# A hybrid decoder step: small products set beside the second mixer's chunks, and a 4 MB state copy issued elsewhere

## What was changed

The fourth, seventh and later chunks each get a small product beside them, in columns from 272 of the same banks: the prefix (j = 3), the sums of compressed keys and values (j = 6), their products (j = 8), and the key flips (j = 7, 9, 10, 11). ScalarE copies them out with the chunk. GpSimd no longer waits for the rows' store before the queries, the loads of the pages wait for the last query step, and the 4 MB copy is issued after four parts of the second feed-forward block.

```diff
 # pool_odd (GpSimd)
-            po.dma_start(win_s[0, :, 0:508].rearrange("b k r g d -> b k (r g d)"),
-                         state_win_kv[0, :, 4:512].rearrange("b k r g d -> b k (r g d)")).then_inc(stored, 16)
...
             po.dma_start(conv_s[0].rearrange("b j n -> (b j) n"), c_rows[0:2 * NB, 1]).then_inc(crow_stored, 16)
-            po.wait_ge(crow_stored, 32)
             pool_queries(po)
 # load_keys (SyncE)
-            for s, n in ((crow_stored, 32), (conv_ready, 2), (pre_ready, 1), (kc_ready, 1), (vc_ready, 1), (table_keys_in, 16)):
+            for s, n in ((step_done, STEP_Q + 2), (crow_stored, 32), (conv_ready, 2), (pre_ready, 1), (kc_ready, 1), (vc_ready, 1), (table_keys_in, 16)):
 # pe_odd (TensorE)
+            def beside(j):
+
+                b = 2 * ((j + 1) % 4)
+                if j == 3:
+                    pe.wait_ge(cm_in, 16 * 27)
+                    for c in range(2):
+                        mm = flip(pe, ps[:, b, HALF + 16 * c:HALF + 16 * c + 16], cs_rows[0:2 * NB, 128 * c:128 * c + 128])
+                elif j == 6:
+                    for kv in range(2):
+                        mm = compress(pe, b, HALF + 32 * kv, lambda p: kvtok[:, p, 128 * kv:128 * kv + 128], 4, kv, 32)
+                elif j == 8:
+                    pe.wait_ge(pre_ready, 1)
+                    pe.matmul(ps[:, b, HALF:HALF + 32], cmp_bd[:, 0], pre_p[:, 0:32], start=True, stop=True)
+                    mm = pe.matmul(ps[:, b + 1, HALF:HALF + 128], pre_p[:, 32:160], cmp_bd[:, 1], start=True, stop=True)
+                else:
+                    at, t0 = (256, 0) if j == 7 else (256, 2) if j == 9 else (512, 0) if j == 10 else (512, 2)
+                    for t in range(2):
+                        mm = flip(pe, ps[:, b + t, HALF:HALF + 128], kvtok[:, t0 + t, at:at + 128])
+                    if t0 == 2:
+                        mm = flip(pe, ps[:, b, HALF + 128:HALF + 128 + TS], kvtok[0:TS, 4, at:at + 128])
+                return mm
...
                 mm = chunk(hi, lo, j, j % 3)
+                if j == 3 or j >= 6:
+                    mm = beside(j)
...
-            pe.wait_ge(q_ready, 4 * GQ)
-            for b, at in ((4, 256), (6, 512)):
-                for t in range(4):
-                    flip(pe, ps[:, b, 128 * t:128 * t + 128], kvtok[:, t, at:at + 128])
-                mm = flip(pe, ps[:, b + 1, 0:TS], kvtok[0:TS, 4, at:at + 128])
-            mm.then_inc(ktf_done, 1)
-            pe.wait_ge(cu_ready, 2)
-            pe.wait_ge(cm_in, 16 * 27)
-            for c in range(2):
-                mm = flip(pe, ps[:, 0, 16 * c:16 * c + 16], cs_rows[0:2 * NB, 128 * c:128 * c + 128])
-            mm.then_inc(prefix_flip, 1)
-            for kv in range(2):
-                mm = compress(pe, 1, 32 * kv, lambda p: kvtok[:, p, 128 * kv:128 * kv + 128], 4, kv, 32)
-            mm.then_inc(pre_done, 1)
-            pe.wait_ge(kt_ready, 4)
+            pe.wait_ge(kt_ready, 2)
             for c in range(2):
                 flip(pe, ps[0:2, 4, 128 * c:128 * c + 128], cvp[:, c, SEQ:SEQ + 2])
...
-            pe.wait_ge(pre_ready, 1)
-            pe.matmul(ps[:, 2, 0:32], cmp_bd[:, 0], pre_p[:, 0:32], start=True, stop=True)
-            pe.matmul(ps[:, 3, 0:128], pre_p[:, 32:160], cmp_bd[:, 1], start=True, stop=True).then_inc(kc_done, 1)
-            pe.wait_ge(rows_ready, 4)
+            pe.wait_ge(q_ready, 4 * GQ)
+            pe.wait_ge(kt_ready, 4)
 # the program of GpSimd
-            for r in (2, 3, 4):
-                pool_squares(po, r)
+            pool_squares(po, 2)
+            po.wait_ge(part_done, PART + 4)
+            po.dma_start(win_s[0, :, 0:508].rearrange("b k r g d -> b k (r g d)"),
+                         state_win_kv[0, :, 4:512].rearrange("b k r g d -> b k (r g d)")).then_inc(stored, 16)
+            pool_squares(po, 3)
+            pool_squares(po, 4)
             pool_odd(po, C)
```

More of the change, by code:

```diff
@@ L1620, in trunk @@
         cu_ready, conv_ready = sem("cu_ready"), sem("conv_ready")
-        ktf_done, kt_ready = sem("ktf_done"), sem("kt_ready")
+        kt_ready = sem("kt_ready")
         pre_done, pre_ready, kc_done, kc_ready, vc_ready = (sem(n) for n in (
@@ L1928, in pe_odd @@
                 mm.then_inc(step_done, 1)
+            def beside(j):
[18 more added lines that the diff above has]
+                return mm
             waits = ((kv_ready, 4), (gt_ready, 1), (gt_ready, 1), (gt_ready, 3), (bg_ready, 1), (bg_ready, 2),
-                     (cg_ready, 1), (cg_ready, 2), (cu_ready, 1), (cu_ready, 2), (q_ready, 4), (q_ready, 8))
+                     (cg_ready, 1), (cg_ready, 2), (cu_ready, 1), (cu_ready, 2), (q_ready, 4), (kt_ready, 1))
             for j, (s_free, n_free) in enumerate(waits):
@@ L2012, in flips @@
                 j = s % 8 // 2
+                if s == 0:
+                    pe.wait_ge(rows_ready, 4)
                 pe.wait_ge(scaled, 2 * s + 2)
@@ L2180, in act_odd @@
                 wait_chunk(act, 2 + c)
+                if c == 1:
+                    act.copy(cvs[:, :, :, 0:2], ps[:, 0, HALF:HALF + 4 * NB].rearrange("p (c b j) -> p c b j", c=2, b=NB)
+                             ).then_inc(prefix_ready, 1)
                 act.copy(halves(cgT[:, c]), banks(6 - 6 * c)).then_inc(cg_ready, 1)
@@ L2197, in act_odd @@
                             ps[r, b + 1, SPLIT:HALF].rearrange("p (b t) -> p b t", b=NB), s).then_inc(q_ready, 1)
[L2198 to L2207, removed]
+                if p == 0:
+                    act.copy(pre_p[:, 0:32], ps[:, b, HALF:HALF + 32])
+                    act.copy(pre_p[:, 32:160].rearrange("p (j n) -> p j n", j=4),
+                             ps[:, b, HALF + 32:HALF + 64].unsqueeze(1).broadcast_to([128, 4, 32])).then_inc(pre_ready, 1)
+                elif p == 2:
+                    act.wait_ge(cm_in, 16 * 27)
+                    act.activation(kcT_p, ps[:, b, HALF:HALF + 32], ACT.Identity, bias=k_bias).then_inc(kc_ready, 1)
+                else:
+                    kt, t0 = (ktS, ktW)[p // 4], (0, 2)[p in (3, 5)]
+                    if t0 == 2:
+                        act.copy(kt[:, SEQ:T], ps[:, b, HALF + 128:HALF + 128 + TS])
+                    act.copy(kt[:, 128 * t0:128 * t0 + 256].rearrange("p (t n) -> p t n", t=2),
+                             ps[:, b:b + 2, HALF:HALF + 128]).then_inc(kt_ready, 1)
             act.wait_ge(rows_done, 2)
@@ L2210, in act_odd @@
             act.copy(c_rows[0:2 * NB, 1], ps[0:2 * NB, 5, 0:256]).then_inc(rows_ready, 1)
-            act.wait_ge(kc_done, 1)
-            act.wait_ge(cm_in, 16 * 27)
-            act.activation(kcT_p, ps[:, 2, 0:32], ACT.Identity, bias=k_bias).then_inc(kc_ready, 1)
             act_queries(act)
@@ L2248, in act_queries @@
                     act.wait_ge(pv_done, 8 * p)
+                    if p == 1:
+                        act.wait_ge(crow_stored, 32)
                     act.copy(oT[:, p - 1, 0:SEQ], ps[:, 6 + (p - 1) % 2, :]).then_inc(o_ready, 1)
@@ L2253, in act_pre @@
             act.copy(pre_k.rearrange("p a b n -> p (a b n)"), ps[:, 0, :]).then_inc(sums_ready, 1)
-            act.wait_ge(pre_done, i + 2)
+            act.wait_ge(pre_done, i + 1)
             act.copy(preS.rearrange("p a n -> p (a n)"), ps[:, 1, :]).then_inc(pre_ready, 1)
         def act_pair(act, i, last=False):
-            act.wait_ge(kc_done, i + 2)
+            act.wait_ge(kc_done, i + 1)
             act.activation(kcS.rearrange("p b n -> p (b n)"), ps[:, 2, 0:256], ACT.Identity, bias=k_bias).then_inc(kc_ready, 1)
@@ L2294, in dve_odd @@
                     dve_odd_split(dve, STEP_Q + 1, C)
-            dve.wait_ge(kc_done, 1)
+            dve.wait_ge(kc_ready, 1)
             dve.wait_ge(cm_in, 16 * 27)
-            dve.tensor_tensor(vc_p, ps[:, 3, 0:128], v_bias, ALU.add).then_inc(vc_ready, 1)
+            dve.tensor_tensor(vc_p, ps[:, 3, HALF:HALF + 128], v_bias, ALU.add).then_inc(vc_ready, 1)
             dve_queries(dve, C)
@@ L2383, in dve_pair @@
             dve.tensor_scalar(eP[0:TS], const("row_token", TS)[:, ds(i * 128, 128)], 1.0, None, ALU.mult).then_inc(qP_ready, 1)
-            dve.wait_ge(kc_done, i + 2)
+            dve.wait_ge(kc_done, i + 1)
             dve.tensor_tensor(vcS[0:NCS], ps[0:NCS, 3, 0:256].rearrange("p (b n) -> p b n", b=2),
```

## What the kernel has to compute

```python
def _odd_mixer(h, pos0, past_kv, win_buf, conv_buf, w_in, ...):
    z = h @ w_in
    q, kv, gt, bg, cg, xin = jnp.split(z, [o1, o2, o3, o4, o5], axis=-1)
    ...
    kv_cmp = _compress(kv_all[:, :, 0], cmp_pos_w, cmp_w, cmp_b)   # compressed keys and values
    ...                                                            # three attentions: compressed, selected, window
    new_win = win_src[:, -wlen:]                                   # win_s: 508 old rows of each batch and 4 new ones
    u = cg * xin
    full = jnp.concatenate([conv_buf, u], axis=1)                  # conv_buf is the prefix
    conv = full[:, 0:T] * conv_w[0]
    for j in range(1, CONV_K):
        conv = conv + full[:, j:j + T] * conv_w[j]
    y = jnp.concatenate([o, bg * conv], axis=-1) @ w_out
    return y, new_rows, new_win, full[:, -(CONV_K - 1):]
```

## Baseline

| what | value |
|---|---|
| time, median of 3 | 2656.42 us (2654.97 to 2659.08) |
| profiled execution | 2657.36 us, span 2655.4 us, mean granted clock 0.956 |
| TensorE busy | 2473.8 us (93%) |
| 1640 to 1711 us: first part of the second mixer | TensorE 51.81 us busy, granted clock 0.87 |
| 1711 to 1786 us: the 12 chunks | TensorE 74.12 us busy, clock 0.97 |
| 1786 to 1820 us | TensorE 16.96 us busy, GpSimd 23.52 us, clock 0.57 |
| TensorE idle before its first chunk | 15.8 us, released by VectorE's low part of the weights |
| casts of weights in the second feed-forward block | at 894.64, 906.70, 918.75 us, one per part |

### One profiled run, no edit

One profiled execution on the slowest core, in us unless ns is written; L12 is line 12 of the kernel. 1 busy time (PEld: TensorE's weight loads), 2 busy tenths in 40 slices (PEclk: granted clock), 3 DMA queues, 4 the chain that ended last, 5 costly groups with the idle time before them and its releaser, 6 DMA issues.

```text
span 2655.4 us, 44718 instructions
## 1 busy us (share of the span) xinstructions
PE 2473.8 (93%) x18826; PEld 2298.4 (87%) x18826; DVE 1085.8 (41%) x1560; ACT 634.0 (24%) x902; POOL 376.3 (14%) x471
## 2 busy tenths in 40 slices
PE   7999998999998999999999998897886778999997
PEld 7999997997778999998999997894554567999997
DVE  5443445323425442445442444115644324442442
ACT  3211123222112211222211112223542202211122
POOL 1000001401121000001000001306766501000001
PEclk9999999999799999999999999996898889999999
DMA  5223222203032223122213212412127623222211
GB/s 171 76 77 114 78 65 84 97 33 106 20 92 95 96 71 119 64 80 95 95 51 109 96 60 70 138 48 80 50 67 203 179 45 111 96 71 94 89 60 54
DMA packets 216675, 232.31 MB, mean 87 GB/s; under 512 B 13626, under 2 KB 203371, under 8 KB 216329
## 3 DMA queue, kind: packets, MB, share of 16 engines
q1 hardware_dynamic: 204992, 199.53, 24.0%
q0 software_dynamic: 10912, 28.48, 3.5%
q10 hardware_dynamic: 624, 2.23, 0.2%
HBM read 220.89 MB, written 13.55 MB: 88 GB/s over the span
## 4 chain that ended last, share of the span: by engine, by line
PE 87%; DVE 5%; POOL 2%; DMA 2%; ACT 2%; issue 1%; POOLq 0%; SPq 0%; DVEq 0%; ACTq 0%
PE ps L361 59%; PE ps L1017 6%; PE ps L1003 5%; PE ps L1911 3%; POOL ring L1814 1%; PE ps L2007 1%; PE ps L1119 1%; PE ps L2018 1%; PE ps L2036 1%; DMA ring<-in_w_in_odd_dram 1%; PE ps L2152 1%; DVE h_lo L575 1%; PE ps L1926 1%; PE ps L2095 1%; DVE pages_t L570 1%
## 5 line engine op out<-in xcount | busy, mean ns | idle before, releaser
L361 PE MATMUL ps<-h_hi,w_split 128*128 128x272 f32 x5632 | 944.9, 290 | 35.2 <-DVE h_lo L575 24.5
L361 PEld LDWEIGHTS ps<-h_hi,w_split 128*128 128x128 f32 x5632 | 801.7, 189 | 38.1 <-issue 29.7
L361 PE MATMUL ps<-h_lo,w_split 128*128 128x272 f32 x2816 | 586.5, 290 | 0.0
L361 PE MATMUL ps<-g_hi,w_split 128*128 128x272 f32 x2816 | 466.3, 287 | 0.0
L361 PEld LDWEIGHTS ps<-h_lo,w_split 128*128 128x128 f32 x2816 | 445.7, 190 | 0.0
L361 PEld LDWEIGHTS ps<-g_hi,w_split 128*128 128x128 f32 x2816 | 396.5, 188 | 0.0
L430 ACT CAST w_split<-ring 128x2048 fp32r<-128x2048 f32 (+2 forms) x148 | 247.2, 1670 | 365.3 <-PE ps L361 363.9
L437 DVE TENSOR_TENSOR w_split<-ring,w_split 128x2048 fp32r<-128x2048 f32 (+2 forms) x152 | 304.9, 2007 | 47.3 <-ACT w_split L430 46.7
L361 PE MATMUL ps<-g_lo,w_split 128*128 128x272 f32 x1408 | 291.4, 288 | 0.0
L475 DVE TENSOR_TENSOR ns<-ps,ns 128x544 f32<-128x544 f32 x88 | 63.7, 724 | 475.5 <-PE ps L361 474.7
L450 ACT ACTIVATE ns<-ns 128x544 f32<-128x544 f32 x88 | 58.0, 659 | 820.2 <-DVE ns L475 820.2
(11 more groups left out here) (406 smaller groups left out, 2477.3 us busy)
## 6 DMA issues: line engine op xcount, KB each, us to landing
ring<-in_w_ffn_in_dram SPq DMA_DIRECT2D x88, 1024.0 KB, 7.5
ring<-in_w_ffn_out_dram SPq DMA_DIRECT2D x48, 768.0 KB, 4.6
ring<-in_w_in_even_dram SPq DMA_DIRECT2D x13, 1024.0 KB, 5.4
pages_t<-in_cache_nsa_kv_dram SPq DMA_DIRECT2D x80, 128.0 KB, 2.2
pages_t<-in_cache_nsa_kv_dram SPq DMA_DIRECT2D x160, 64.0 KB, 2.4
ring<-in_w_ffn_out_dram SPq DMA_DIRECT2D x16, 512.0 KB, 5.4
ring<-in_w_in_odd_dram SPq DMA_DIRECT2D x8, 768.0 KB, 6.2
pages_t<-in_cache_nsa_kv_dram POOLq DMA_DIRECT2D x48, 128.0 KB, 3.9
```

The lines of the kernel that those rows point to most:

```text
L361: mm = pe.matmul(ps[:, b + s, 0:HALF], w, v[:, HALF * s:HALF * s + HALF], start=first and q == 0, stop=last and q == 2)
```

## Forecast, written ahead of the run

The prediction took two stretches of the second mixer, on the chain that ends last, to leave TensorE short of work. Copy 15 us plus products 17 us made 32 us less, about 2625 us, range 2616 to 2638 us.

## On the chip

Change in run time: -1.0%.

The kernel after took 2636.05 us (median of 7 runs, 2621.96 to 2645.97), the kernel before 2659.15 us in the same 7 rounds: a ratio of 0.9899, 95% interval 0.9866 to 0.9933. A second series gave 2634.14 us (6 runs) beside 2663.78 us (11 runs), ratio 0.9892, interval 0.9875 to 0.9910. So the change takes off 23 to 30 us by the medians. The profiled execution took 2632.39 us, with a span of 2630.7 us beside 2655.4 us.

A forecast was written before the change was run, and what follows sets the result against it.

The forecast's parts named there:

- The sum on record: Second mixer: 15 us from moving the copy plus 17 us from products beside the chunks, 32 us less, about 2625 us.
- The copy's term: Ahead of the second mixer's first chunk: with the 4 MB copy gone, 14 to 15.5 us come back, summed as 15.
- The forecast's other check: Ahead of the chunks: the weight load lands near 1688, its two splits end about when TensorE is free.
- That the copy costs the load's time: Second mixer: a 768 KB weight load takes 23.11 us with the copy in flight, where the median is 6.5 us.
- That the feed-forward block has room for the copy: Feed-forward part: loads issued about 30 us before their split; even 29 us beside the copy fits, cost 0 to 3 us.
- the strongest way to be wrong: Feed-forward part has no slack: two successive steps wait for weights, 46 us in all, about 2670 us; chance of slower 0.02.
- The products' term: Behind the last chunk: gap falls from 35 to some 14 us, chunks cost about 4 us more, about 17 us back.

## Looking back

### Why the prediction was right

**The main cause.** The change gives 28.1 us in the second mixer, in both executions that were profiled: 180.3 us from the end of the feed-forward block to the first probability flip became 152.2 us. 28 us of 2659 us are 1.06%, and the two series measured 1.01% and 1.08%. The larger piece is the convolution. GpSimd computes it in 22 us and must have done with it before it scales the first probabilities; it needs the prefix, and the prefix, the old rows of the convolution's state, was flipped only behind the last chunk. With the prefix alone put back there the gap between the last chunk and the first probability flip went from 12.9 to 32.9 us, and the kernel took 2653.6 us, 12.3 us less than the kernel before instead of 23 to 30 us less; with the prefix alone moved forward in the kernel before, the gap went from 35.5 to 21.4 us and the kernel from 2665.9 to 2650.7 us. The smaller piece is the 4 MB copy, 10 us by the trace: 7.8 us of TensorE's idle time ahead of the chunks and 2.2 us of lower clock behind it.

**The sum on record** was 15 us by the copy and 17 us by the products beside the chunks, 32 us, and 2625 us in all. The time was 2636 us, within the range of 2616 to 2638 us, though near its upper end. Where the time goes was told rightly; that it lies inside, with 2 us to spare, is owed to the width of the range as well.

**The copy's term was mis-sized: 15 us forecast, 10 us measured.** The forecast read 15.8 us of TensorE's idle time before its first chunk matmul. The view of the source line gives it as

```profile
  DVE ring_lo L1690: 15.8, 2
```

with a count of 2, and the two are one wait seen twice: by the weight load and by the matmul, which are kept as separate engines. The waits of TensorE alone in that stretch say what it is:

```profile
PE ps L1911 <- DVE ring_lo L1690: 7.7, 1, 7.7
```

The time from the feed-forward block to the first chunk matmul fell by that much, from 70.5 to 62.7 us. The forecast's other check, that the load and its two splits would be through some 16 us earlier, was right: measured from the feed-forward block the second split ended at 53.5 us instead of 70.5 us. But TensorE wasn't free at 1694.7 us, where the forecast had it: its key-value products ran to 1702.8 us, so that the split is now ready 9 us before it is needed. What the forecast left out stood behind the wait. TensorE's clock fell to its lower level (1.2 GHz, 0.50 in the profile) in the idle time and stayed there for the first 5 us of the chunks: their first 10 us had a mean granted clock of 0.74 with the copy in the mixer and 1.00 without. With the copy alone moved, the chunks took 72.1 us instead of 74.3. Together 10.0 us. A footnote of the Trainium skill, "Advanced Engine Details and Errata", section "Clock Domains", says that on trn2 the array's clock is gated to 1.2 GHz when idle; the trace agrees, with 0.50 in the second half of the 7.7 us of waiting, and 1.00 at the same place without the wait.

**That the copy costs the load's time was right.** A 768 KB load stood in the chain for 23.11 us beside the copy, for 23.12 us when the copy was put back into the new kernel, and its like lands in 5.3 us (median) without it. The Trainium skill's "DMA: Bandwidth & Descriptors", section "Issuing engines are not separate DMA queues", says that transfers issued by different engines run on the same 16 DMA engines and interleave. By that rule the load, issued by SyncE, is slowed by a copy that GpSimd issued, and the trace agrees: its time went from 23.1 us to the median 5.3 us when the copy left.

**That the feed-forward block has room for the copy was right.** It does not have it because the loads stay short: a 1 MB load issued behind the copy took 22.4 us there instead of 7.5, about as long as the one in the mixer. But two parts of the block last 24.1 us and the loads are issued a step ahead, so that this one landed some 7 us before the next cast of weights, and the parts stayed at 12.05 us each. From the second block to the end of the third the kernel took 755.5 us before and 755.4 and 755.3 us after. What the forecast named as the strongest way to be wrong, two steps of this block that each wait for weights, 46 us in all, didn't come.

**The products' term was right: 17 us forecast, 18.1 us measured.** The gap behind the last chunk fell from 35.5 to 12.9 us, 22.6 us less (forecast 35 to 14), and the chunks took 4.5 us more with the products beside them (72.1 to 76.6 us, both without the copy; forecast 4). The two parts do not add up by themselves. The prefix moved alone took 14.1 us from the gap, since the small products and VectorE's maximum stood next behind the convolution; everything but the prefix took 2.6 us (35.5 to 32.9 us), of which 1.9 us are GpSimd's dropped wait for a store; both together took 22.6 us.

**What the sum couldn't hold.** The 2625 us were counted from 2656.42 us, the median of three runs, and the kernel before took 2659.15 us over seven, and 2663.78 and 2665.9 us in later series. The sum less the right amount, from the right start, would have been 2659 - 28 = 2631 us. The 5 us that are left lie within the spread, and no run accounts for them one by one: with the same code in the first mixer one fixed instruction in the feed-forward block behind that mixer came at 884.5 to 898.5 us over seven profiled executions, and the part of the second mixer from the first probability flip to the start of the last feed-forward block took between 413.6 and 422.4 us. Over 600 to 700 us, in code that all seven share, the granted clock was 1.00 in one and 0.91 to 0.95 in the others. What decides it in a given execution was not found, and it makes totals of four to eight runs uncertain by some us: the kernel after with the copy put back is 10 us slower in the second mixer up to the first probability flip, only 2 to 4 us slower by its median, and no slower by its ratio to the kernel before in its own series (0.9886, beside 0.9899 and 0.9892). So the copy's 10 us rest on the traces, in both directions; with it alone moved out of the mixer the total fell by 14.8 us (ratio 0.9931, interval 0.9904 to 0.9959), which shows that it gains but not how much.

### What to carry to other kernels

A long transfer that nothing waits for belongs in a stage whose loads are issued a whole step ahead, not beside the first loads of a stage that starts its ring anew: the same 23 us copy stretched a load to 22 or 23 us in both places, and cost 10 us in one and nothing in the other. A slow engine's chain starts when the last of its inputs is there, however small, so look for the last thing it needs and where that could be made; here two flips of 16 columns held 22 us of GpSimd, and free columns of a bank gave them a place. When an idle time is read from a list, see whether one wait is in it once per engine, and add what the lower clock takes behind it.

### What the runs showed of the hardware that was not expected

A wait of TensorE is longer than it looks: 7.7 us of idle time before the chunks cost 2.2 to 2.4 us more in the chunks behind it, by the granted clock (mean 0.74 and 0.75 over the first 10 us, 1.00 without the wait). A copy of 4 MB between two places in DRAM can hold up one weight load for nearly its whole length: 23.1 us for 768 KB and 22.4 us for 1 MB, beside copies of 23.3 and 23.6 us. And equal code has unequal clocks: over 600 to 700 us the mean granted clock was 1.00 in one execution and 0.93 in another of kernels that are the same up to there, with TensorE busy all 100 us in both.
